# Context half of the second block's input projection as 18 unsplit jobs among the experts

## The chip, the cores and the metric

The kernel runs on one core of a Trainium2 chip. The metric is device time in microseconds (us) of one execution. Three runs of the kernel before took 1751.91, 1757.91 and 1760.03 us, median 1757.91. One more execution was recorded by the hardware profiler: 1757.54 us, with a span of 1755.8 us from its first to its last instruction.

## The reference

Two blocks follow each other on 256 tokens of width 1024. The first is a mixer with four branches and a mixture of 32 experts. The second is a transformer of two layers over the 256 tokens `x` and 256 context tokens `ctx`. What matters here is the first layer of the second block. Both token sets go through the same projection `w_in` after a scaling and shift that come from a condition; `x` is the output of the experts, the context is an input of the kernel:

```python
h  = x  * (1.0 + sc1)  + sh1
hc = xc * (1.0 + csc1) + csh1
qa, ka, va, qb, kb, vb = jnp.split(t @ w_in, EVEN_SPLITS, axis=-1)   # for t = h and t = hc
qa, ka = _rms_norm_2(qa, q_gain), _rms_norm_2(ka, k_gain)            # over heads of 64
```

The queries of `x` then attend to the keys of `x` and of the context, in 8 dense heads (`a`) and 8 heads with a neighbourhood bias (`b`); the queries of the context attend to the context alone. `x` also gets a rotary embedding on `qa` and `ka`; the context does not.

## The kernel before

Activations are kept with features on the 128 partitions and tokens along the free dimension, in 8 chunks of 128 features. Weights lie in one array `wall` as tiles of 128x1024 fp32 (512 KB), in the order in which TensorE needs them. SyncE (SP) issues one DMA per tile, waits for the slot's earlier tile to be free before each, and goes through all tiles in one queue.

*Two forms of product.* In the split form (`split_sum`, L1045) a weight tile `w` is divided by ScalarE into a rounded high part `w_hi` (L1906) and by VectorE into the rest `w_lo` (L2459), both fp32r; the activations too. A product is then three fp32r matmuls. Three split tiles are kept (`SPLIT_RING`), so tile n+3 can be split once tile n is used up. In the plain form one fp32 matmul takes the tile as it is; the trace shows it as two records (two LDWEIGHTS and two MATMUL). Everything after the experts is split.

*The expert stage* (428 to 666 us). 47 blocks of 32 token slots run one after the other: 32 experts and 15 extra blocks for experts with more tokens (`moe_blocks`). TensorE does for block n: up products (`moe_up`, L1646), the scatter of block n-2 (`moe_scatter`, L1682), a transpose (`moe_turn`, L1658) and the down products of block n-1 (`moe_down`, L1666). Each expert has six weight tiles, used unsplit. They go through 21 slots: 6 of the ring and 15 "far" slots in other buffers (`FAR_ROUTED, FAR_LOW, FAR_SPARE, FAR_TURNED = 4, 4, 3, 4`). From tile 144 on (`CTX_TILE`) only 12 slots are used (`moe_slots`), because the context takes the place of others. ScalarE evicts, VectorE multiplies and makes selections, GpSimd copies the tokens of each block (L974).

*The context before.* GpSimd loads the context to `XC[:, :, 256:512]` ahead of routing (L913). In blocks 38 to 45 ScalarE scales one chunk a block and rounds it (`context_high`, L2031), VectorE takes the rest (`context_low`, L2608), so that the split context lies beside the split `x` when the norm of the experts' output is done.

*The projection* (683.8 to 798.3 us). After that norm (`layer_norm("b")` on ScalarE and VectorE, `norm_sums("b")` on TensorE) TensorE runs the jobs of `L0_ORDER` on 512 columns, `x` and context together, with 18 weight tiles: jobs 0 to 4 queries and key of the `a` heads, 5 their values (by token, 128 columns at a time), 6 to 9 queries and 10 to 13 keys of the `b` heads, then four tiles of values. Among them stand sums of squares (`qms`) for the norm over heads and the rotation (`rope0`). ScalarE evicts each job (L2309) and squares; VectorE makes the means (L3101), reciprocals (L3108), scalings (L3110) and the rope (L3114 to L3117), with its splits of weight tiles in between in a fixed order. TensorE waits for all of it, and for the mask of the neighbourhood bias (`na_masked`), before `attention("att2")`.

*The bias.* `na_bias` is read by 32 DMAs of GpSimd (L958), issued between the context's load and the routing; VectorE adds the mask in blocks 16 to 23.

*The modulation.* `modulation("b")` and `("c")`, four small VectorE operations each (L2895 to L2902), run in expert block 2.

## Time and profile before

| | |
|---|---|
| median of three runs | 1757.91 us |
| profiled execution: its time, its span | 1757.54 us, 1755.8 us |
| TensorE matmuls (PE) busy | 1634.1 us, 93% |
| weight loads (PEld, beside PE) | 1308.5 us, 75% |
| VectorE (DVE), ScalarE (ACT), GpSimd (POOL) busy | 919.2, 707.3, 194.2 us |
| share of the chain that ended last on PE | 85% |
| DMA | 302.00 MB, mean 172 GB/s; 374 to 408 GB/s in the expert stage |

In rows of engines a line gives the engine, the line of the kernel, the operation, output and inputs by name with shapes, the count (x), and in brackets the idle time before it with what ended that. PEclk is the granted share of TensorE's clock. A wait "<- issue" is one in which the profile shows no event that the engine waited for.

### The profile page before, as it was taken

How to read it: one execution, taken by the hardware profiler on the slowest of the kernel's cores; microseconds unless marked ns; L12 is line 12 of the kernel's file. 1: busy time of each engine (PE TensorE's matmuls, PEld its weight loads, DVE VectorE, ACT ScalarE, POOL GpSimd, SP SyncE). 2: the span in 40 equal slices, each digit the busy share in tenths (PEclk: the TensorE clock that was granted, in tenths of full speed). 3: DMA queues.
4: the chain of work that ended last, by engine and by line, in shares of the span. 5: the costliest groups of instructions: out<-in, count | busy, mean ns of one | idle time of the engine just before them, and what ended most of it. 6: DMA issues, size and time to landing. Idle time of an engine off the chain costs nothing.

```text
span 1755.8 us, 36512 instructions
## 1 busy us (share of the span) xinstructions
PE 1634.1 (93%) x14589; PEld 1308.5 (75%) x14589; DVE 919.2 (52%) x1733; ACT 707.3 (40%) x1379; POOL 194.2 (11%) x288
## 2 busy tenths in 40 slices
PE   8998999887878888999999999999999999989997
PEld 6775788875665665886675888888885877869997
DVE  4422524776333334285756555345535655568685
ACT  4211325543111134227745333233335555655455
POOL 0020010040000001003423000000013002220001
PEclk9999999898999999999999999999999999999999
DMA  6598534478999995220015322222225430255552
GB/s 247 204 246 299 201 108 157 144 210 274 374 407 408 371 362 222 78 85 25 1 60 207 130 96 90 103 84 97 95 97 213 138 118 13 85 195 189 180 193 73
DMA packets 84416, 302.00 MB, mean 172 GB/s; under 512 B 10080, under 2 KB 12128, under 8 KB 84128
## 3 DMA queue, kind: packets, MB, share of 16 engines
q1 hardware_dynamic: 80144, 288.92, 45.7%
q0 software_dynamic: 2736, 7.35, 1.7%
q10 hardware_dynamic: 1376, 3.47, 0.5%
q8 instruction: 117, 1.92, 0.4%
q14 instruction: 43, 0.35, 0.1%
HBM read 345.56 MB, written 3.15 MB: 199 GB/s over the span
## 4 chain that ended last, share of the span: by engine, by line
PE 85%; DVE 6%; issue 4%; DMA 2%; ACT 2%; ACTq 0%; POOL 0%; POOLq 0%; SPq 0%; DVEq 0%
PE bank L1048 48%; PE bank L1004 23%; PE bank L1646 5%; PE bank L1666 3%; PE bank L1072 2%; PE bank L1682 2%; DMA ring<-wall 2%; PE bank L1658 1%; DVE w_lo L2459 0%; DVE SV L2507 0%; DVE BIG L2700 0%; DVE bank L2506 0%; DMA par<-params 0%; ACT w_hi L1906 0%; DMA XC<-xin 0%
## 5 line engine op out<-in xcount | busy, mean ns | idle before, releaser
L1048 PE MATMUL bank<-BIG_f32r,w_hi 128*128 128x256 f32 (+1 forms) x2208 | 545.7, 336 | 4.6 <-DVE w_lo L2459 2.6
L1048 PEld LDWEIGHTS bank<-BIG_f32r,w_hi 128*128 128x128 f32 x2208 | 375.6, 188 | 61.5 <-issue 14.9
L2459 DVE TENSOR_TENSOR w_lo<-ring,w_hi 128x1024 fp32r<-128x1024 f32 x216 | 267.2, 1248 | 219.4 <-ACT w_hi L1906 218.1
L1048 PE MATMUL bank<-BIG_f32r,w_lo 128*128 128x256 f32 (+1 forms) x1136 | 381.7, 336 | 0.0
L1906 ACT ACTIVATE w_hi<-ring 128x1024 fp32r<-128x1024 f32 x216 | 225.0, 1052 | 159.4 <-PE bank L1048 152.9
L1048 PE MATMUL bank<-AR_f32r,w_hi 128*128 128x256 f32 (+1 forms) x968 | 249.1, 339 | 2.2 <-DVE w_lo L2459 2.2
L1048 PEld LDWEIGHTS bank<-BIG_f32r,w_lo 128*128 128x128 f32 x1136 | 214.3, 189 | 24.8 <-issue 0.7
L1048 PEld LDWEIGHTS bank<-AR_f32r,w_hi 128*128 128x128 f32 x968 | 166.3, 189 | 26.2 <-issue 6.6
L1004 PE MATMUL bank<-XC,ring 128*128 128x256 f32 x656 | 148.0, 384 | 5.5 <-DMA XC<-xin 5.0
L1048 PE MATMUL bank<-AR_f32r,w_lo 128*128 128x256 f32 (+1 forms) x440 | 145.9, 332 | 0.0
L1004 PEld LDWEIGHTS bank<-XC,ring 128*128 128x128 f32 x656 | 125.3, 192 | 24.2 <-DMA ring<-wall 4.9
L890 POOL TENSOR_SCALAR BIG<-con,SV 128x128 f32<-128x128 f32 x112 | 70.4, 641 | 473.1 <-DVE SV L2513 460.3
L2507 DVE TENSOR_REDUCE SV<-bank 128x1 f32<-128x512 f32 (+1 forms) x112 | 60.4, 572 | 95.6 <-PE bank L1004 95.0
L1048 PEld LDWEIGHTS bank<-AR_f32r,w_lo 128*128 128x128 f32 x440 | 83.2, 189 | 9.7 <-issue 0.7
L1934 ACT ACTIVATE BIG<-bank,SV 128x512 f32<-128x512 f32 (+1 forms) x112 | 66.0, 596 | 59.6 <-DVE SV L2507 59.6
L1004 PE MATMUL bank<-BIG,con 128*32 128x64 f32 (+4 forms) x762 | 68.0, 286 | 9.2 <-DVE BIG L2949 3.9
L2366 ACT ACTIVATE AR<-bank 128x512 f32<-128x512 f32 (+1 forms) x44 | 21.7, 492 | 119.8 <-PE bank L1048 119.8
L3185 DVE TENSOR_SCALAR AR<-AR,par 128x512 f32<-128x512 f32 (+1 forms) x44 | 21.2, 481 | 84.9 <-ACT AR L2366 84.5
L3066 DVE TENSOR_TENSOR AR<-AR,bank 128x64 f32<-128x64 f32 x47 | 10.4, 222 | 101.6 <-ACT AR L2272 101.6
L1072 PEld LDWEIGHTS bank<-con,BIG 128*128 128x128 f32 x354 | 39.6, 143 | 28.0 <-issue 16.9
L1004 PEld LDWEIGHTS bank<-BIG,con 128*32 128x32 f32 (+2 forms) x762 | 36.4, 128 | 32.3 <-issue 21.0
L924 POOL TENSOR_TENSOR lnst<-BIG 128x512 f32<-128x512 f32 (+1 forms) x4 | 4.1, 1015 | 504.1 <-DVE BIG L3159 481.3
(406 smaller groups left out, 2312.3 us busy)
## 6 DMA issues: line engine op xcount, KB each, us to landing
ring<-wall SPq DMA_DIRECT2D x423, 512.0 KB, 4.3
BIG<-wall SPq DMA_DIRECT2D x93, 512.0 KB, 11.2
w_extra<-wall ACTq DMA_DIRECT2D x15, 2048.0 KB
w_extra<-wall ACTq DMA_DIRECT2D x15, 1024.0 KB
AR<-wall SPq DMA_DIRECT2D x10, 512.0 KB, 10.1
con<-wall SPq DMA_DIRECT2D x10, 512.0 KB, 10.9
lnst<-wall SPq DMA_DIRECT2D x7, 512.0 KB, 12.9
BIG<-t_rows POOLq DMA_DIRECT2D x16, 128.0 KB, 12.8
```

The source lines that it names most:

```text
L890: nc.gpsimd.tensor_scalar(diag[:, (2 * p + q) % 4, :], c_("ident"), SV[:, 80 + 2 * (p % 4) + q:81 + 2 * (p % 4) + q], None, ALU.mult)\
L1004: ins = nc.tensor.matmul(o, lhsT, rhs, start=start, stop=stop, **kw)
L1048: ins = nc.tensor.matmul(o, l, r, start=start and n == 0, stop=stop and n == 2, **kw)
L1072: note(nc.tensor.transpose(o, i, ident), done)
L1646: ins = nc.tensor.matmul(ps[0][32 * g:32 * g + 32, 0:P], Xb[:, n % 2, k, :], w[:, c0:c0 + P], start=k == 0, stop=k == KC - 1, tile_positio ...
L1666: ins = nc.tensor.matmul(ps[2][32 * g:32 * g + 32, 0:S], m_hT[:, n % 2, k, :], w[:, g * S:(g + 1) * S], start=k == 0, stop=k == 1, tile_po ...
L1682: ins = nc.tensor.matmul(ps[4 + g][:, c * S:(c + 1) * S], y_parts[r, part, c * P:(c + 1) * P], m_selT[r, n % 2, :], start=n == 0 and c == ...
L1906: f(w_hi[:, i % SPLIT_RING, :], ring[:, t % RING, :], ACT.Copy).then_inc(w_high, 1)
L1934: frees(f(Pb[:, u % NP, 0:nk], bank(act, (st, "S", t, q))[:, 0:nk], ACT.Exp, bias=SV[:, u % 4:u % 4 + 1], accum_out=SV[:, 8 + u % 4:9 + u ...
L2366: frees(f(gp[:, j % 2, 0:ns, 1:S + 1], b[:, 0:n].rearrange("p (a b) -> p a b", a=ns), ACT.Copy), (f"l{l}g", j))
L2459: V.tensor_tensor(w_lo[:, i % SPLIT_RING, :], ring[:, t % RING, :], w_hi[:, i % SPLIT_RING, :].bitcast(F32), ALU.subtract).then_inc(w_spli ...
L2507: tell(V.tensor_reduce(SV[:, u % 4:u % 4 + 1], b[:, 0:pairs[t][q]["nk"]], AX.X, ALU.max, negate=True), "att_negmax")
```

## The change

The context half leaves the projection. The projection's weights are in `wall` twice now: 18 tiles more (`ctx_part`) go with the experts' stream, one after the up tiles of each of 18 blocks.

- GpSimd scales the context right after its load, once the jobs that use that buffer before are evicted, into `hc` (fp32, not split). For this VectorE runs `modulation("b")` ahead of the first norm.
- In blocks 2, 4, ..., 36 TensorE runs `context_block(j)` between the transpose and the down products: 8 plain products of 256 columns, or 16 of 128 columns for the five jobs by token (j = 5 and j >= 14). ScalarE evicts each job (`context_out`) behind that block's Silu.
- Squares (VectorE, block 37), their sums (TensorE, blocks 38, 40, 42) and reciprocals (VectorE, blocks 39 to 45) of the context follow in the experts; two square roots stand in `layer_norm("b")` on ScalarE, the scalings beside those of `x` on VectorE.
- The projection, its evictions, means, reciprocals and scalings run on 256 columns.
- Attention has keys and values in two buffers, so scores over 512 keys are two products of 256.
- `FAR_LOW` is 2, so there are 19 slots, all used to the end, the last 13 tiles in far slots only. The load of `na_bias` moves behind the experts on GpSimd's queue, and GpSimd adds the mask.

```diff
-CTX_FROM = 38
+CTX_BLOCKS = 18
+MOE_TILES = 6 * (EXPERTS - 1) + CTX_BLOCKS
+CTX_BESIDE = {2 + 2 * j: j for j in range(CTX_BLOCKS)}
+CTX_SQUARED = 37
+CTX_SUMS = {38 + 2 * j: j for j in range(3)}
+CTX_RECIP = {39: 0, 41: 1, 43: 2, 44: 3, 45: 4}
...
             items += [(b, q) for q in range(4)]
+        if i in CTX_BESIDE:
+            items.append(("ctx", CTX_BESIDE[i]))
...
-FAR_ROUTED, FAR_LOW, FAR_SPARE, FAR_TURNED = 4, 4, 3, 4
+FAR_ROUTED, FAR_LOW, FAR_SPARE, FAR_TURNED = 4, 2, 3, 4
...
-        q = min(to_the_end if i >= CTX_TILE else held, key=lambda q: held[q])
+        q = min((q for q in held if q >= RING or i < MOE_TILES - FAR), key=lambda q: held[q])
...
             gp_.dma_start(XC[:, :, S:2 * S], ctxin.rearrange("k p t -> p k t")).then_inc(sem("ctx_in"), 16)
+            gp_.wait_ge(sem("ctx_in"), 16)
+            gp_.wait_ge(sem("mods"), 1)
+            for h in range(4):
+                b, use = job[("out1", h)]
+                gp_.wait_ge(bank_ready[b], use)
+            for k in range(KC):
+                nc.gpsimd.tensor_scalar(hc[:, k, :], XC[:, k, S:2 * S], SC1[:, 0, 0, k, 1:2], MOD[:, 0, k, 1:2],
+                                        ALU.mult, ALU.add).then_inc(sem("ctx_hidden"), 1)
...
             new_x("b")
+            gp_.wait_ge(sem("moe_out"), MOE_BLOCKS)
+            gp_.wait_ge(sem("na_rows"), 16)
+            for h in range(8):
...
+                        gp_.dma_start(dst, src).then_inc(sem("na_bias"), 16)
+            gp_.wait_ge(sem("na_bias"), 16 * 32)
+            for h in range(8):
+                nc.gpsimd.tensor_tensor(na_bias[:, h, :, :], na_bias[:, h, :, :], bc(c_("na_mask"), 2), ALU.add)\
+                    .then_inc(sem("na_masked"), 1)
...
+                        for c in range(pairs[t][0]["nk"] // S if st != "att3" else 0):
+                            for q, s in enumerate(pairs[t]):
+                                last = c == s["nk"] // S - 1
+                                mm(bs[q][:, c * S:(c + 1) * S], s["q"], s["k"][c], True, not on_pe(s),
+                                   (st, "S", t, q) if last and not on_pe(s) else None)
...
+            def context_block(j):
+                w = tile("moe", tile_at["ctx", j])
+                if j:
+                    pe.wait_ge(sem("ctx_block_out"), j)
+                else:
+                    pe.wait_ge(sem("ctx_hidden"), KC)
+                by_token = j == 5 or j >= 14
+                for t in range(2 if by_token else 1):
+                    ts = slice(t * P, (t + 1) * P)
+                    for k in range(KC):
+                        cs = slice(k * P, (k + 1) * P)
+                        if by_token:
+                            ins = nc.tensor.matmul(ps[3][:, ts], hc[:, k, ts], w[:, cs], start=k == 0, stop=k == KC - 1)
+                        else:
+                            ins = nc.tensor.matmul(ps[3][:, 0:S], w[:, cs], hc[:, k, :], start=k == 0, stop=k == KC - 1)
...
                 if n < MOE_BLOCKS:
                     moe_turn(n)
+                if n in CTX_BESIDE:
+                    context_block(CTX_BESIDE[n])
+                if n in CTX_SUMS:
+                    context_sums(CTX_SUMS[n])
                 if 1 <= n <= MOE_BLOCKS:
                     moe_down(n - 1)
             norm_sums("b")
-            x = in_split(512)
-            pe.wait_ge(sem("ctx_split"), KC)
-            split_pair([("l0in", 0), ("l0in", 1)], "l0in", 0, x, [open_(("l0in", n)) for n in range(2)], 0)
+            x = in_split(S)
+            split_pair([("l0in", 0), ("l0in", 1)], "l0in", 0, x, [open_(("l0in", n))[:, 0:S] for n in range(2)], 0)
...
+            def context_out(j):
+                act.wait_ge(sem("ctx_block"), j + 1)
...
+                f(o, b, ACT.Copy, scale=HEAD_SCALE if 6 <= j < 10 else 1.0).then_inc(sem("ctx_block_out"), 1)
...
+            evacuated(dve, "mods")
+            modulation("b")
             step(V.memset(iota, 1.0))
...
                 step(V.scalar_tensor_tensor(Q0[:, m, :], Q0[:, m, :], g, tq[:, m, :], ALU.mult, ALU.mult), "q0_normed")
+                if m == 0:
+                    dve.wait_ge(sem("ctx_rms"), 2)
+                tell(V.scalar_tensor_tensor(Q0c[:, m, :], Q0c[:, m, :], g, tqc[:, m, :], ALU.mult, ALU.mult), "ctx_normed")
```

## Rows read from the trace of the kernel before

**Rows 1.** the page: span and busy time of the engines.

```profile
span 1755.8 us, 36512 instructions
...
PE 1634.1 (93%) x14589; PEld 1308.5 (75%) x14589; DVE 919.2 (52%) x1733; ACT 707.3 (40%) x1379; POOL 194.2 (11%) x288
```

**Rows 2.** windows: us, busy us and records of each engine, PEclk, DMA share, GB/s.

```profile
480.00:600.00 120.00, 97.28 (x2305) 73.44 (x2299) 43.26 (x126) 21.12 (x71) 9.88 (x23) 0.96 1.03 407
...
683.80:798.30 114.50, 113.47 (x534) 91.92 (x533) 53.20 (x56) 34.71 (x48) 0.00 (x0) 1.00 0.28 101
...
100.00:113.00 13.00, 13.00 (x167) 1.00 1.03 192
```

**Rows 3.** chain that ended last, 655 to 800: start us, us, what.

```profile
676.64 6.11 DMA ring<-wall
...
733.52 39.20 PE bank L1048 x168
```

**Rows 4.** waits of PE, 428 to 665: total us, times, longest us.

```profile
PE bank L1646 <- issue: 19.9, 16, 1.5
PE bank L1682 <- issue: 9.9, 5, 2.5
PE bank L1666 <- issue: 6.0, 5, 1.9
...
PE bank L1646 <- DMA w_extra<-wall: 2.0, 1, 2.0
```

**Rows 5.** DMA, 480 to 600: packets and MB; KB and us to landing.

```profile
q8 instruction: 18, 0.29, 1.0%
...
ring<-wall SPq DMA_DIRECT2D x30, 512.0 KB, 12.2
```

**Rows 6.** weight loads in time, experts and first block: start, us, idle before.

```profile
459.94 0.55 PEld L1682 LDWEIGHTS bank<-AR_f32r 32*128 32x128 f32 x16 [0.20 <-issue]
...
463.63 0.54 PEld L1682 LDWEIGHTS bank<-AR_f32r 32*128 32x128 f32 x16 [0.20 <-issue]
...
114.66 0.30 PEld L1004 LDWEIGHTS bank<-AR 64*64 64x64 f32 x6 [1.60 <-issue]
```

**Rows 7.** pace of products: plain fp32 in time, split L1048 by windows.

```profile
25.05 10.63 PE L1004 MATMUL bank<-XC,ring 128*128 128x256 f32 x48 [0.50 <-ACT AR L2114]
...
340.00:360.00 20.00, 20.00 (x171) 20.00 (x170) 1.00 0.58 194
...
730.00:770.00 40.00, 37.05 (x158) 29.70 (x159) 1.00 0.22 78
714.00:723.00 9.00, 9.00 (x83) 9.00 (x82) 1.00 0.17 60
```

**Rows 8.** VectorE in the projection, in time.

```profile
745.90 3.35 DVE L3108 RECIPROCAL BIG<-BIG 128x512 f32<-128x512 f32 x1 [3.94 <-ACT BIG L2293]
749.29 0.75 DVE L3110 SCALAR_TENSOR_TENSOR AR<-AR,par,BIG 128x512 f32<-128x512 f32 x1
750.07 1.23 DVE L2459 TENSOR_TENSOR w_lo<-ring,w_hi 128x1024 fp32r<-128x1024 f32 x1
```

**Rows 9.** GpSimd ahead of the experts, in time; its DMAs.

```profile
373.88 19.68 POOL L958 DMA_DIRECT2D AR<-na_rows  x32
409.87 1.33 POOL L961 TENSOR_TENSOR AR<-con,AR 128x512 f32<-128x512 f32 x1 [16.31 <-DVE AR L3004]
...
AR<-na_rows POOLq DMA_DIRECT2D x32, 64.0 KB, 7.8
```

**Rows 10.** attention of layer 0 on PE, in time.

```profile
803.57 1.09 PE L1072 MATMUL bank<-con,BIG 128*128 128x128 f32 x8
...
805.84 0.70 PE L1004 MATMUL bank<-AR 64*128 64x256 f32 x4
...
810.75 1.13 PE L1004 MATMUL bank<-AR 64*128 64x512 f32 x4
```

**Rows 11.** modulation on VectorE, in time.

```profile
441.03 0.17 DVE L2895 TENSOR_SCALAR SC<-MOD 128x16 f32<-128x16 f32 x1
```

More of the change, by code:

```diff
@@ L179, in stream_plan @@
     assert len(early) == len(IN_BLOCKS) + 4 * KC + ADA // P + 2 * KC
-    moe = {("moe", n): len(early) + n for n in range(6 * (EXPERTS - 1))}
+    moe = {("moe", n): len(early) + n for n in range(MOE_TILES)}
     after = {item: len(early) + len(moe) + i for i, item in enumerate(late_stream())}
@@ L737, in build @@
             + [("l0in", m) for m in range(7, 14)] + [("rope0", m) for m in range(5)] \
-            + [("l0vals", t) for t in range(4)]
+            + [("l0vals", t) for t in range(2)]
         add(*L0_ORDER)
@@ L1722, in _ @@
                     w = tile("l0in", n)
-                    for t in range(4):
+                    for t in range(2):
                         ts = slice(t * P, (t + 1) * P)
@@ L1726, in _ @@
                             cs = slice(k * P, (k + 1) * P)
-                            last = t == 3 and k == KC - 1
+                            last = t == 1 and k == KC - 1
                             split_sum(b[:, ts], (x[0][:, k, ts], x[1][:, k, ts]), (w[0][:, cs], w[1][:, cs]),
@@ L1736, in _ @@
                 cs = slice((k % 2) * 512, (k % 2 + 1) * 512)
-                for t in range(4):
+                for t in range(2):
                     ts = slice(t * P, (t + 1) * P)
@@ L1742, in _ @@
             pe.wait_ge(sem("q0_roped"), 5)
-            for t in range(4):
+            pe.wait_ge(sem("ctx_normed"), 5)
+            for t in range(2):
                 evacuated(pe, ("l0vals", t))
@@ L3424, in lay_out @@
     after["l1out"] = tiles(blocks(v["l1_w_out_2"]))
-    wall = np.concatenate([first_part, experts, np.stack([after[stage][n] for stage, n in late_stream()])])
+    ctx_part = np.concatenate([after["l0in"][:14], tiles(blocks(v["l0_w_in_2"][:, 1792:]))])
+    wall = np.concatenate([first_part, experts, ctx_part, np.stack([after[stage][n] for stage, n in late_stream()])])
     assert wall.shape[0] == stream_plan()[2] + 6, (wall.shape, stream_plan()[2])
```

150 lines of the change are left out of this document (77 added, 73 removed).

## The prediction

> **What bounds the kernel now.** I began with the page: TensorE is busy for 93% of a span of 1755.8 us [rows 1]. The profiled execution took 1757.54 us, so 1.74 us lie around its span; the median of the three timed runs is 1757.91 us, 0.37 us away. The sum below is made on 1757.54.
>
> Then the view by windows, for the two stages that the change touches [rows 2]. The input projection of the second block (683.80 to 798.30 us) has TensorE busy for 113.47 of 114.50 us at full granted clock, DMA at 0.28: it is made of matmuls, and the chain of waits says the same (39.20 us in one piece of split matmuls) [rows 3]. What is taken off TensorE there is gained until another engine is late.
>
> The expert stage (428 to 665.6 us) looks different: between 480 and 600 us TensorE is busy for 97.28 of 120 us and the DMA engines are full, at 407 GB/s [rows 2]. The question is who makes TensorE wait. The wait list answers that it waited for a weight transfer once, 2.0 us; the other long ones are called "issue": 16 waits of 19.9 us in all before the up products, 5 of 9.9 before the scatter, 5 of 6.0 before the down products, together 35.8 us in 26, none over 2.5 [rows 4]. The median tile takes 12.2 us to land [rows 5], while 21 slots at 1.28 us a tile (0.524 MB at 407 GB/s) are 27 us: tiles lie ready for some 14 us. So the stream is full but not late.
>
> What the issue waits are follows from a count. In 120 us the instruction queue q8 moved 18 packets [rows 5], while TensorE ran 2305 matmul and 2299 weight-load records [rows 2]: 256 records a packet. Pieces of that size are 36 in the stage (47 blocks of 196 records), against 26 pauses; where none falls, blocks follow one another at 3.69 us (459.94, 463.63 us) against 237.6/47 = 5.06 us on average [rows 6]. So TensorE drains its queue at the end of each piece of program and then stands. Long records cover this: the projection has no such pause in 114.5 us. A pause needs short records just ahead of it, not a piece run quickly: at 114.66 us there is one of 1.60 us after a run of small 64x64 products, in a stretch where 256 records take some 10 us (167 matmuls and as many loads in 13 us) [rows 2, 6].
>
> **The change, part by part.** *Context jobs in the expert stage.* 13 jobs have the weight block stationary and 256 context columns moving, in plain fp32: 8 products, two records each. Such records run at 10.63 us for 48 [rows 7], or 0.218 us each without the tail of the last, so 16 x 0.218 = 3.5 us a job, 45.3 us in all. Five jobs (1 and the last 4 values) are by token: 16 products of 128 columns, 32 records. The nearest row is the split token job, 83 records of 128 columns in 9.00 us = 0.108 us [rows 7]; the transposes of attention give the upper bound, 8 in 1.09 us = 0.136 [rows 10]. That is 3.5 to 4.4 us a job; I take the lower, the same product form, 17.5 us. The five sums of squares are 10 records of 0.218 = 2.2 us. Together 65 us of TensorE time.
>
> How much of it fills pauses? (a) The one wait for weights, 2.0 us [rows 4], is for the first reload of an extra expert, in the up products of block 3; the first job comes just before: minus 2. (b) The fetch pauses: they average 35.8/26 = 1.4 us and reach 2.5 us [rows 4]. I take the longest as the whole fetch, with nothing left in the queue; then queued short records normally cover about 1.1 us, an estimate of 60 records at 18 ns (3.69 us for the 196 records of a block). A pause goes if about 15 of these are context records of 0.11 or 0.22 us. A job of 32 or 64 records covers some 80 to 100 of the 256 places at which the end of a piece can fall: 0.35 to 0.4 of a pause per job, 18 x 0.38 x 1.4 = 9.6 us. But the jobs add 13 x 32 + 5 x 64 + 20 = 756 records, 3 pieces, some 3 us more of pauses. Net minus 6.5. Bounds: nothing hidden, to every job hiding one whole pause (25 us). The DMA is no new limit: 18 more tiles are 9.4 MB, 23.2 us at 407 GB/s, less than the stage grows; with 19 slots in place of 21 a tile still has 24 us for 12. VectorE's squares and reciprocals and ScalarE's copies lie in blocks where both are mostly idle (43.26 and 21.12 us busy of 120) [rows 2]; the copy stands ahead of the block's next eviction, which waits for later products anyway. SP issues 18 more transfers in the same queue. The projection's first tiles get ring slots earlier, but what TensorE waits for there (6.11 us of DMA in the chain) [rows 3] are modulation tiles, whose slots VectorE's splits free after the norm: 0. Expert stage: 65 - 2 - 6.5 = **+56.5 us**.
>
> *The projection, x alone.* Thirteen jobs of 24 products go from 512 to 256 columns: 37.05 us for 158 is 0.2345 us, 20.00 us for 171 is 0.117 us [rows 7], so 13 x 24 x 0.1175 = 36.7 us less. The token job loses half of 96 products of 0.108 us, 5.2 us; the values half of 96 of 0.2345 us (their width stays 512), 11.3 us; the five sums of squares half of 4.4 us, 2.2 us. That is 55.4 us. What is late next is VectorE. Over jobs 8 to 12 it has for each job one weight tile to split (1.23 us), one reciprocal (3.35 us for 512 columns, 1.7 for 256 as an estimate) and now two scalings (0.75 us for 512, some 0.45 each) [rows 8]: 3.85 us against 2.8 us of TensorE. Five times 1.05 less what the three split buffers hold, then the rope ahead of the last tiles: 4 us come back. If the reciprocal did not get shorter, 5.5 us a job, 8 us more. **-51 us**, bounds -55 and -43.
>
> *The bias of the neighbourhood attention.* Its 32 transfers leave GpSimd's queue ahead of routing (19.68 us of issuing, all waited out before 409.87 us) and go behind the second norm; the mask goes from VectorE to GpSimd [rows 9]. From x's arrival: 19.7 us, 7.8 us to land, 8 masks of at most 1.33 us = 38 us, while TensorE asks for it after some 63: hidden, with 25 us to spare. The 8 context scalings of GpSimd, at most 1.33 us each, start when the context has landed, some 380 us, and end before its next task at 409.87 us: hidden as well. If the cover failed, a late mask would hold all of attention; at 25 us too late it would undo half the gain.
>
> *Routing.* The first modulation moves ahead of the first norm, four VectorE operations of 0.17 us (0.2 with the step between) [rows 11], in a stretch where TensorE waits for VectorE: +0.8 us. Bounds 0 and 1.5.
>
> *Attention.* Scores over 512 keys become two products of 256. The two heads run beside each other: 1.13 us for four records of 512 and 0.70 us for four of 256 [rows 10]: 0.27 us for each of 16 pairs, at most 4.3 us, and nothing if the tails overlap. I take the middle: +2.
>
> Sum: 56.5 - 51 + 0.8 + 2 = +8.3, so 1757.5 + 8.3 = **1766 us**. The split form costs 0.35 us a block of 256 columns and the plain one 0.44: on TensorE alone the exchange loses, and the pauses must pay for the difference.
>
> **The rivals.** *The pauses take the jobs in (faster).* If a piece of program is fetched while the one before it runs, and the pause is only what the fetch takes longer than that piece, then any piece with a job in it (4.7 + 3.5 us) has no pause. 18 pauses of 1.4 us = 25 us go, 3 pieces come, and with them the half-pace stretches behind long pauses (a granted clock of 0.96 is 8% of 237 us at 1.2 GHz, worth 9 us). The stage then grows by 65 - 2 - 25 + 3 - 9 = 32 us, and with 48 us off elsewhere (51 less 0.8 and 2) the kernel comes to 1741 us. For it: no pause around 459.94 and 463.63 us, shortly after a slow piece. Against: the pause at 114.66 us behind a long piece. The Trainium skill, "Runtime: NRT & Kernel Launch", section "Instruction fetch mechanics", says that the sequencer fetches the next 256 instructions while it executes the current ones and that the crossing is mostly hidden; by that rule it goes this way. The trace bears out the 256, not the hiding: 35.8 us of pauses in this stage. Chance 0.2.
>
> *The stream sets the pace of the experts (faster).* Then 18 tiles cost 23.2 us and the products lie beside them: 1757.5 + 23.2 - 48 = 1733 us. For it: DMA full from 480 to 600 us. Against: one wait for weights in the whole stage [rows 4]. Chance 0.05.
>
> *VectorE takes over the projection (slower).* The place is jobs 8 to 12; it decides once VectorE needs clearly over 2.8 us a job, because reciprocals of 256 columns stay near 3.35 us or GpSimd's masks, due in the same microseconds, hold VectorE up. At 5.5 us a job it costs 8 us more: 1774 us. For it: VectorE already fills the gaps there, reciprocal, scaling and split end to end [rows 8]. Against: most VectorE times of these rows follow the columns. Chance 0.15.
>
> **How the numbers follow.** My forecast has 0.6, its own range 1756 to 1776 us. A measurement here tells about 0.5% (8.8 us) from no change; that is 1749 to 1767 us around the median. The forecast lies at the upper edge: of its 0.6 half is within, 0.28 above and 0.02 below. The faster rivals add 0.21 to faster and 0.04 to same, the slower one 0.13 to slower and 0.02 to same: faster 0.23, same 0.36, slower 0.41. Below, the range reaches to the first rival, 1739; above it takes the slower rival with nothing hidden in the experts (6.5 us more) and almost nothing off for the split of attention (2 us more): 1782 us.
>
> **What would show it.** The profile after should have 18 groups of 16 or 32 plain records in the expert stage, that stage longer by about 56 us, and pauses of 1.4 us still at most piece ends, q8 at 256 records a packet. From the last norm to attention some 63 us in place of 114.5, with VectorE's reciprocals at about 1.7 us and TensorE waiting a few microseconds for split weights from job 8. It is wrong if the stage grows by under 40 us (pauses gone), or if the projection takes over 70 us.

## The result, and the profile after

The changed kernel takes 1741.06 us (median of four, 1734.99 to 1742.12) against 1757.39 us (median of four) for the kernel before: ratio 0.9899, 95% interval 0.9868 to 0.9930. It is 16 us faster, where the forecast had it 8 us slower. The forecast was 1766 us; 1741 us is the time of the first rival, "the pauses take the jobs in". The profiled execution took 1740.14 us.

The page of the changed kernel, the lines that answer to [rows 1]:

```profile
span 1738.4 us, 37255 instructions
...
PE 1640.3 (94%) x14935; PEld 1334.0 (77%) x14935; DVE 918.1 (53%) x1731; ACT 701.6 (40%) x1381; POOL 211.1 (12%) x304
```

TensorE is busy 6 us more in a span that is 17 us shorter. Where, the windows show; the columns are those of [rows 2]: 120 us of the experts, the whole projection, the whole expert stage.

```profile
482.00:602.00 120.00, 113.45 (x2163) 89.99 (x2159) 32.87 (x102) 22.03 (x71) 8.60 (x20) 0.99 1.02 403
719.20:785.50 66.30, 60.38 (x439) 55.98 (x437) 47.60 (x61) 28.64 (x45) 31.50 (x40) 1.00 0.67 192
430.40:700.90 270.50, 251.34 (x4937) 199.43 (x4937) 88.86 (x252) 50.12 (x161) 19.63 (x46) 0.97 0.96 374
```

In the experts TensorE stood for 22.7 of 120 us before [rows 2] and stands for 6.6 now, with the DMA engines as full as before. The waits of TensorE in the whole stage (total us, times, longest), against [rows 4]:

```profile
PE bank L1669 <- issue: 5.8, 7, 1.3
PE bank L1705 <- issue: 3.4, 3, 2.1
...
PE bank L1727 <- issue: 2.9, 3, 1.7
...
PE bank L1669 <- DMA w_extra<-wall: 1.9, 1, 1.9
PE bank L1725 <- issue: 1.0, 1, 1.0
```

The issue waits are 13.1 us in 14; before they were 38.1 in 27 (the 35.8 in 26 of the prediction and one of 2.3 us before a transpose). Stage by stage:

| stage | before, us | after, us | difference | forecast |
|---|---|---|---|---|
| experts | 237.6 | 270.5 | +33.0 | +56.5 |
| second norm | 18.2 | 18.2 | 0 | 0 |
| projection | 114.5 | 66.3 | -48.2 | -51 |
| attention | 90.8 | 90.85 | 0 | +2 |
| attention's end to the end | 866.7 | 862.0 | -4.6 | 0 |

Some 2 us lie ahead of the experts, which start at 424.2 to 434.2 us in the runs below. The last line need not be the change's: in eight executions whose code behind the experts is that of the kernel before, the time from the experts' end to the end ran from 1084.9 to 1090.2 us, and the profiled execution of the kernel before stands at the long end.

### The profile page after: what moved, and what is told of

Its sections match the earlier page's. It is cut to its first block, busy times and chain, and to the rows that moved or that the text cites. A ratio compares the mean times of both kernels' runs of the same rounds, so it can differ in the third digit from the quotient of the medians.

```text
span 1738.4 us, 37255 instructions
## 1 busy us (share of the span) xinstructions
PE 1640.3 (94%) x14935; PEld 1334.0 (77%) x14935; DVE 918.1 (53%) x1731; ACT 701.6 (40%) x1381; POOL 211.1 (12%) x304
## 4 chain that ended last, share of the span: by engine, by line
PE 85%; DVE 8%; issue 3%; ACT 2%; DMA 2%; ACTq 0%; POOL 0%; POOLq 0%; DVEq 0%; SPq 0%
PE bank L1069 45%; PE bank L1025 24%; PE bank L1669 5%; PE bank L1689 3%; PE bank L1727 3%; PE bank L1093 2%; PE bank L1705 2%; DMA ring<-wall 1%; PE bank L1725 1%; DVE w_lo L2519 1%; PE bank L1681 1%; DVE BIG L3165 0%; DVE SV L2567 0%; DVE BIG L2753 0%; DVE bank L2566 0%
## 5 line engine op out<-in xcount | busy, mean ns | idle before, releaser
L1069 PE MATMUL bank<-BIG_f32r,w_hi 128*128 128x256 f32 (+1 forms) x2208 | 518.7, 325 | 8.5 <-DVE w_lo L2519 6.4
L1069 PEld LDWEIGHTS bank<-BIG_f32r,w_hi 128*128 128x128 f32 x2208 | 369.6, 189 | 55.8 <-issue 17.5
L1069 PE MATMUL bank<-BIG_f32r,w_lo 128*128 128x256 f32 (+1 forms) x1136 | 370.2, 326 | 0.0
L2534 DVE TENSOR_TENSOR AR_f32r<-bank,AR_f32r 128x256 fp32r<-128x256 f32 x47 | 20.0, 425 | 107.6 <-ACT AR_f32r L2319 107.6
L1025 PE MATMUL bank<-AR 64*64 64x64 f32 (+3 forms) x648 | 54.1, 300 | 7.1 <-DVE AR L3037 3.6
```

Source lines behind the costliest of these rows:

```text
L1025: ins = nc.tensor.matmul(o, lhsT, rhs, start=start, stop=stop, **kw)
L1069: ins = nc.tensor.matmul(o, l, r, start=start and n == 0, stop=stop and n == 2, **kw)
```

## The experiments

The stage of the experts decides, so most runs ask what makes TensorE stand there and what a context job costs. A piece of program is the 256 instructions that one packet of the instruction queue brings. Theories by letter, as the expectations have them: F, the forecast on record (a pause goes only if long records are the last ones of a piece of program); A, the sequencer stands at the piece's end and fetches only then, but a lead that long records have given it lasts to the end of the piece; B, the rival on record (the next piece is fetched while the present one runs, so that time of any kind hides it); C, the weight stream sets the pace. S came after the first runs: a piece costs its supply a fixed time of some 6.3 us, and TensorE's own time counts only where it is longer. S1 and S2 differ in whether that time comes from the weight stream or from the fetch itself; S1a and S1b in whether the fetch stands behind all that is queued or takes its turn.

| kernel | expert stage, us | issue waits, us in times |
|---|---|---|
| before | 237.6 | 38.1 in 27 |
| changed | 270.5 | 13.1 in 14 |
| changed, second execution | 270.8 | 15.4 in 16 |
| changed, one product a job | 257.9 | 18.3 in 14 |
| changed, one product and a wait a job | 271.2 | 7.9 in 7 (and 46.4 in the 18 made) |
| changed, jobs in halves | 268.1 | 12.3 in 15 |
| before + 18 jobs of 4 products | 241.3 | 28.1 in 25 |
| before + 18 jobs of 8 products | 241.2 | 17.8 in 16 |
| before + 18 jobs of 16 products | 258.1 | 7.9 in 7 |
| the same in 18 blocks running | 273.7 | 20.9 in 16 |
| before, weights hardly streamed | 182.6 | none |
| changed, weights hardly streamed | 246.6 | none |
| before, four tiles under way | 254.6 | 8.8 in 6 |
| before, six tiles under way | 237.6 | 39.2 in 27 |
| version | 263.6 | 10.7 in 13 |
| version, six tiles under way | 264.7 | 10.4 in 10 |

**One product a job.**

```
-                    for k in range(KC):
+                    for k in range(KC - 1, KC):
```

> The changed kernel with each of the 18 context jobs of the experts cut to its last product (two products in a job by token); seven eighths of the context products are left out, all tiles are still streamed and all results still copied out. Theories: (A) the jobs' products fill pauses of TensorE that would be there without them: the stage is 237.5 us before, the products that stay are some 18 x 0.45 = 8 us of long records and hide about as much, so the stage goes back to about 240 us (270.5 in the changed kernel), the issue waits rise from 13 us to about 30, and the kernel takes about 1711 us. (C) the 18 tiles more that are streamed set the pace: the stage stays near 262 us and TensorE waits for transfers, kernel near 1733 us. (F) the forecast on record, in which a product hides only what it hides as one of the last 60 records: the products cost nearly their own time, the stage falls to 270 - 53 = 217 us.

It took 1722.58 us. The stage fell to 257.9 us, not to A's 240 and far from F's 217; C's 262 is the nearest. A new wait had come:

```profile
PE bank L1669 <- DMA BIG<-wall: 13.5, 24, 1.0
PE bank L1669 <- issue: 8.6, 9, 1.6
PE bank L1705 <- issue: 7.0, 3, 3.0
PE bank L1669 <- DMA ring<-wall: 5.1, 9, 0.6
```

The first lines of the waits in this run: TensorE runs out of weights, as C has it, in many short waits. So with 18 tiles more the stream needs some 258 us, and the stage of the changed kernel lies 13 us above that. The stream doesn't set the changed kernel's pace, but it is close. As this floor lies above what A and F expected, the run doesn't decide between them.

**A wait in place of the products.**

```
+                    pe.wait_ge(sem("ctx_block_out"), CTX_BESIDE[n] + 1)
...
+                for _ in range(5):
+                    step(f(o, b, ACT.Copy, scale=HEAD_SCALE if 6 <= j < 10 else 1.0))
```

> As the run with one product a job, and behind each job TensorE stands until ScalarE has copied the result out six times in a row (about 3 to 4 us): the time of a job is spent, but as a wait and not as long products. Seven eighths of the context products are left out. (A) the fetch of the next piece of program begins only when the sequencer has come to the end of its piece, and what hides it is the work queued behind it; a wait leaves nothing queued: issue waits stay at 35 to 40 us as in the kernel before, and the stage is 237 + 18 x (wait + 0.4) us, with waits of 3.5 us about 307 us. (B) the rival on record, in which the next piece is fetched while the present one runs, however slowly it runs: a piece with a wait of 3.5 us in it has no pause, issue waits fall to about 13 us as in the changed kernel, and the stage is about 25 us shorter than under A, some 282 us.

The waits made were 2.6 us each:

```profile
PE bank L1689 <- issue: 27.3, 11, 2.6
PE bank L1689 <- ACT AR L2333: 20.4, 8, 2.6
PE bank L1669 <- issue: 4.6, 4, 1.9
...
PE bank L1705 <- issue: 2.0, 2, 1.7
```

The first two lines are those waits, 18 of 46.4 us in all, and one issue wait of 1.3 us at 661 us, behind the last job. With the last two lines 7.9 us are left of the others. TensorE stood idle for 46.4 us on purpose, and the stage took 271.2 us, as with the products. A falls in the form that it had: a wait hides a fetch as work does. B stands, and F falls with A. A wait isn't quite as good as work, though, as its stage shows:

```profile
432.10:703.30 271.20, 212.00 (x4615) 162.37 (x4615) 88.74 (x252) 84.72 (x251) 19.56 (x46) 0.90 0.95 372
```

The granted clock is 0.90 against 0.97 in the changed kernel: TensorE was busy for 48.5 us of this stage at 0.50, and for 13.5 us there.

**The jobs in halves.**

```
+                if n + 1 in CTX_BESIDE:
+                    context_block(CTX_BESIDE[n + 1], 0)
                 if n in CTX_BESIDE:
-                    context_block(CTX_BESIDE[n])
+                    context_block(CTX_BESIDE[n], 1)
```

> Each context job is cut into two halves (four chunks of the contraction each, or one half of the tokens each), the first in the block before, so that 36 blocks have 8 or 16 long records instead of 18 blocks with 16 or 32. Same products, same tiles. (A) the lead that a job gives lasts only to the end of its piece and is bounded by what the queue holds; halves of 1.75 us are still as long as a pause, and nearly every one of the 36 or so pieces now has one: issue waits fall from 13 us to about 5, stage about 262 us, kernel about 1733 us, ratio to the kernel before 0.986 (0.5% faster than the changed kernel). (B) a piece runs in 4.7 us and its fetch needs about 6.1: with 1.75 us more in every piece no pause is left, kernel about 1730 us. (F) the forecast on record: a half covers nearly as many places as a whole job (60 + 8 of 256 against 60 + 16), so pauses hidden nearly double, 8 us more are gained. No gain at all (within 2 us) would speak against all three and for a bound on the queue by the number of long records.

1740.66 us (six times), ratio 0.9903, interval 0.9881 to 0.9926: no gain, which none of the three expected. The stage is 2.4 us shorter, and the issue waits stayed at 12.3 us in 15. Up to 650 us they are 4.8 us, against 7.9 with whole jobs; behind the last job 7.5, against 5.1. So whole jobs in every second block already hide most of what can be hidden. The bound on the queue by the number of long records, which the expectation names for this case, no run here tests.

**Jobs that nobody reads, in the kernel before.** All else is the kernel before: no tiles, no copies. The number of products is 16, 4 and 8, and in the last of the four runs the blocks are 2 to 19.

```
+                if n in range(2, 37, 2):
+                    for _ in range(16):
+                        note(nc.tensor.matmul(ps[3][:, 0:P], ident, ident, start=True, stop=True), None)
```

> The kernel before, with nothing of the change, and in every second block of the experts (18 blocks) 16 plain products of 128 columns of constants into an unused bank, 32 records, about 3.7 us each: 66.6 us of TensorE time that nobody reads; no tile, no copy, no other engine. (A) and (B): 18 pauses of 1.4 us go, stage 237.5 + 66.6 - 25 = 279 us, issue waits 38 to about 13 us, kernel about 1799 us. (F) the forecast on record: 66.6 - 6.5, stage about 298 us, kernel about 1818 us. If the saving came from the other parts of the change (transfers, slots, ScalarE's copies), the stage would also be about 300 us.

1772.77 us. The stage of the kernel before, the same here, and the products made:

```profile
428.10:665.60 237.50, 193.43 (x4559) 145.23 (x4559) 85.94 (x263) 50.52 (x159) 19.59 (x46) 0.96 0.96 377
```

```profile
427.50:685.60 258.10, 244.10 (x5135) 202.38 (x5135) 85.97 (x263) 50.43 (x159) 19.54 (x46) 0.99 0.91 348
```

```profile
L1701 PE MATMUL bank<-con 128*128 128x128 f32 x576 | 67.4, 275 | 1.5 <-issue 1.5
```

The stage grew by 20.6 us for 67.4 us of products. That is better than A and B had it, and far from F. So the saving is there without the other parts of the change. The 46.8 us saved are 30.2 us of issue waits and 16.7 us by which the experts' own products are busy for less (193.4 us in the kernel before; 244.1 - 67.4 = 176.7 here). A part of the latter is TensorE's clock: it was busy for 19.6 us at a granted clock of 0.50 in the stage before and for 3.0 us here. At 0.50 it does about half as much (in the run of short products below 64 records in 3 us, and 116 at 0.99), so that is worth some 8 us, an estimate.

> The kernel before with 4 plain products of 128 columns of constants in every second block of the experts (18 blocks): 144 records, 16.8 us of TensorE time. The theory after the first runs, (S) supply: a piece of 256 records costs the program's supply about 6.3 us, its own issue and the fetch of the next one together, and TensorE's time counts only where it is longer than that; then only the 144 added records cost, 144/256 x 6.3 = 3.5 us, and the stage is 241 us (239 to 244). (F) the forecast on record, in which long records hide a pause only as the last of a piece: 16.8 less about 2.5, stage 252 us.

> The same with 8 such products a job: 288 records, 33.7 us of TensorE time. (S) supply: 288/256 x 6.3 = 7.1 us, stage 245 us (243 to 250, as the last blocks have no job and keep their pauses while the others come near to TensorE's own time). (F): 33.7 less about 4, stage 267 us. With the run of 16 products (+20.6 us for 67 us) the three make a curve: flat at first, then as steep as TensorE's time.

They took 1761.93 and 1755.68 us, with stages of 241.3 and 241.2 us: 17 and 34 us of products cost 3.7 us both, where F had 252 and 267 us. The curve is the one expected, flat and then steep. The price that S gives a record isn't: those expectations counted matmul records only, and the loads beside them count too, so that S would have asked 7 and 14 us. A fixed 6.3 us a piece falls.

> The same 18 jobs of 16 products as in the run that took 258.1 us, but in blocks 2 to 19, one in each, none afterwards. (S) with a queue that holds not much more than one piece: in the first 18 blocks a piece has far more TensorE time than it needs, the surplus is lost, and the 28 blocks behind keep the pace of the kernel before (5.06 us): 237.5 + 18 x (3.70 + 3.75 - 5.06) = 281 us. (F) and a clock that stays up through the stage because of the extra products would not mind where they stand as much: F 298 us in both places, the clock alone 258 us in both. Under S the place is worth 22 us.

1790.16 us, stage 273.7, which is 15.6 us worse than the same work spread out (S had 281, 22 us worse). The two parts of the stage, with and without jobs, by windows:

```profile
428.00:560.00 132.00, 128.72 (x2317) 113.85 (x2318) 33.10 (x105) 16.14 (x55) 8.73 (x21) 0.99 0.78 282
560.00:702.00 142.00, 118.11 (x2820) 89.86 (x2818) 53.31 (x158) 34.31 (x104) 11.12 (x26) 0.99 0.95 370
```

In the first part not one issue wait, and the DMA engines busy for 0.78; in the second 20.9 us of issue waits, and 0.95. That put the question that the next runs ask: do the pauses hang on TensorE's records at all, or on what the DMA engines have to do?

**Short products where the DMA engines are full, and where they are idle.**

```
+                if n in (20, 30):
+                    short_products(ps[3], 64)
...
+                        if st == "att2" and t == 4:
+                            for _ in range(128):
```

> The kernel before with runs of short plain products of constants, in the form of the up products (32 columns stationary, 128 moving, four groups of columns): 256 of them (512 records, two pieces) in block 20 and in block 30 of the experts, where the DMA engines are full, and 512 (1024 records, four pieces) in the fifth pair of the attention that follows the projection, where they move about 2 GB/s. What is told apart is why a piece of 256 short records costs 6.3 us where TensorE needs some 4.0 to 4.7. (S1) the fetch of the next piece waits among the weight transfers: then the pauses of about 1.4 to 2.1 us appear in the experts only, and in attention the 1024 records run through in about 16 to 19 us with pauses under 0.5 us. (S2) the fetch takes its 2.2 to 2.6 us by itself: pauses of the same size at each end of a piece in both places, attention's run about 24 to 26 us, kernel near 1757 + 2 x 12 + 25 = 1806 us (S1: about 1798).

The expectation leaves out the loads again: attention's run is 1024 matmul records and 1024 loads, eight pieces and not four, and the runs in the experts are four pieces each. It took 1814.87 us, above what either theory had. The run in block 20 and the run in attention, in time, then windows of both (last columns: granted clock, DMA share, GB/s):

```profile
535.56 3.70 PE L1647 MATMUL bank<-con 128*32 128x128 f32 x128 [1.50 <-issue]
541.75 11.08 PE L1647 MATMUL bank<-con 128*32 128x128 f32 x340 [2.50 <-issue]
...
844.78 26.93 PE L1245 MATMUL bank<-con 128*32 128x128 f32 x980
```

```profile
536.00:539.00 3.00, 3.00 (x120) 3.00 (x112) 0.00 (x0) 0.00 (x0) 0.00 (x0) 1.00 1.03 411
...
545.00:548.00 3.00, 3.00 (x116) 3.00 (x112) 0.00 (x0) 0.00 (x0) 0.00 (x0) 0.99 0.03 5
...
845.00:872.00 27.00, 27.00 (x982) 26.74 (x975) 0.00 (x0) 0.00 (x0) 0.00 (x0) 1.00 0.02 5
```

In attention eight pieces, a packet of the instruction queue every 3.56 us, run through without a pause. In block 20 a run of 128 matmul records and their loads, one piece, stands between two pauses of 1.50 and 2.50 us while the engines are full. Then the stream has no free slot left and stops (share 0.03), and 340 matmul records follow one another without a pause. In block 30 it is the same: pauses of 1.80 and 0.58 us, then 307 records without one. The same instructions, in the same stage, pause only while weights are streamed. S2 falls.

**The experts with hardly any stream.** Waits, transfers and products are all there, but most tiles move 64 of their 1024 columns.

```
+                    part = slice(0, 64 if in_moe and t >= moe0 + RING + FAR else TILE)
-                    sp.dma_start(slot(t), src).then_inc(w_ready[slot_at[t]], 16)
+                    sp.dma_start(slot(t)[:, part], src[:, part]).then_inc(w_ready[slot_at[t]], 16)
```

> The kernel before with 165 of the 186 expert tiles transferred only in their first 64 of 1024 columns (the rest of those weights is left out; every transfer, wait and product stays). (S1) a piece of program is fetched while the one before it runs, and what makes the fetch longer than the piece is that it shares the DMA engines with the weights: without the weights nearly all of the 38 us of issue waits go, the stage falls from 237.5 us to 190 to 200, kernel about 1715 us. (S2) the fetch by itself needs the 6.3 us a piece: stage 237, issue waits 38 us.

> The changed kernel with 185 of its 204 expert tiles transferred only in their first 64 columns (the rest of those weights is left out). (S1) there are no pauses that the context jobs could fill, and they cost what they take: stage 255 to 265 us, that is some 65 us more than the kernel before without its stream; with 48 us off in the projection the changed kernel is then slower than the kernel before by 15 to 20 us, by the same exchange that is 16 us faster with the stream. (S2) stage 270 us, pauses as before, still 33 us above the other kernel.

They took 1708.62 and 1711.99 us. The waits of TensorE in the kernel before without its stream, all of them:

```profile
PE bank L1647 <- POOL AR L975: 4.4, 1, 4.4
PE bank L1659 <- ACT AR L2271: 2.4, 4, 0.8
PE bank L1683 <- DVE AR_f32r L2475: 2.1, 2, 1.1
PE bank L1647 <- DMA w_extra<-wall: 2.0, 1, 2.0
```

The whole stage:

```profile
434.10:616.80 182.70, 175.84 (x4559) 136.57 (x4559) 86.09 (x264) 50.49 (x159) 19.63 (x46) 0.99 0.19 47
```

Not one issue wait: 38.1 us became none, and the stage 182.6 us. Both kernels from 480 to 600 us, the kernel before first:

```profile
480.00:600.00 120.00, 119.10 (x3125) 92.99 (x3128) 58.49 (x174) 33.22 (x107) 13.71 (x32) 1.00 0.16 36
```

```profile
480.00:600.00 120.00, 120.00 (x2349) 97.27 (x2349) 35.88 (x111) 23.97 (x78) 9.40 (x22) 1.00 0.14 31
```

Without the stream the context half costs 246.6 - 182.6 = 64.0 us, what the forecast's sum of products says (65; the products themselves were busy for longer, as the table below has it). The changed kernel is then not faster but 3.4 us slower, in one execution of each. That is less than the 15 to 20 us expected, since 10 us of it were lost or won ahead of the stage: the experts started at 434.2 us in the one and at 424.2 in the other, where the changed kernel otherwise starts them 2 us later.

**Fewer tiles under way.** Does the fetch stand behind everything that is queued? The edit is shown with four; a second run has six.

```
+                    if in_moe and t >= moe0 + RING + FAR:
+                        landed_in(sp, t - 4)
```

> The kernel before with one wait more in the weight stream of the experts: a tile's transfer is issued only when the fourth tile ahead of it has landed, so that at most four tiles (2 MB, 5.2 us at 407 GB/s) are under way in place of some nine (12.2 us from issue to landing). Nothing is left out. (S1a) the fetch stands behind all that is queued on the engines: it gets shorter by about half, the issue waits fall from 38 us to under 10, and the stage goes down to what the stream itself needs, some 220 us (89.5 MB at 407 GB/s); kernel about 1738 us. (S1b) the fetch takes its turn with the weights however many are queued: no change, stage 237 us. If four tiles don't keep the engines busy, TensorE waits for weights instead, and the stage gets longer.

1766.19 us, stage 254.6: few issue waits (8.8 us), but TensorE waits for weights, and such a wait hides a fetch too.

```profile
PE bank L1648 <- DMA ring<-wall: 14.8, 21, 1.8
PE bank L1648 <- DMA BIG<-wall: 10.9, 17, 1.2
PE bank L1648 <- issue: 4.7, 4, 1.9
PE bank L1684 <- issue: 4.1, 2, 2.4
```

> The kernel before with at most six expert tiles under way (a tile is issued when the sixth ahead of it has landed). With four under way the issue waits fell from 38.1 to 8.8 us, but the stream fell to 354 GB/s and TensorE waited 33 us for weights, and a wait of any kind hides a fetch, so that the cause of the fall stayed open. Six tiles are 3.1 MB, some 7.7 us at 407 GB/s. (S1a) the fetch stands behind what is queued: the stream keeps its 407 GB/s, issue waits about 15 to 20 us, stage 220 to 228 us, kernel about 1742 us. (S1b) the fetch takes its turn however many are queued: stage 237 us with 38 us of issue waits, or longer with waits for weights in place of some of them.

1754.54 us. Six tiles keep the stream full. 480 to 600 us in the run with six, and the time from issue to landing:

```profile
480.00:600.00 120.00, 97.08 (x2310) 72.83 (x2303) 43.76 (x128) 21.35 (x72) 10.30 (x24) 0.97 1.03 406
```

```profile
BIG<-wall SPq DMA_DIRECT2D x50, 512.0 KB, 7.6
```

A tile lands in 7.6 us after its issue instead of 12, the queue is shorter by a third, and the issue waits are 39.2 us in 27, the stage 237.6: nothing changed. S1a falls, S1b holds: what counts is that the engines are busy, not how much is queued.

**The masks on GpSimd.**

```
-                nc.gpsimd.tensor_tensor(na_bias[:, h, :, :], na_bias[:, h, :, :], bc(c_("na_mask"), 2), ALU.add)\
+                nc.gpsimd.tensor_tensor(na_bias[:, h, 0, 0:1], na_bias[:, h, 0, 0:1], c_("na_mask")[:, 0:1], ALU.add)\
```

> The changed kernel with the eight masks of the neighbourhood bias on GpSimd cut to one column each (the mask is left out of the bias). In the changed kernel they run from 747.6 to 760.2 us, and VectorE's operations of those microseconds are stretched (splits 1.95 and 2.30 us against 1.23). If this is what made the projection 66.3 us and not the 63.5 of the forecast, the projection takes about 63 us here and the kernel about 1738 us. If VectorE's own work was under-sized, it stays at 66 us.

1736.41 us. VectorE in the changed kernel and GpSimd beside it, then VectorE without the masks:

```profile
751.67 1.75 DVE L3165 RECIPROCAL BIG<-BIG 128x256 f32<-128x256 f32 x1 [0.24 <-ACT BIG L2354]
753.46 0.66 DVE L3167 SCALAR_TENSOR_TENSOR AR<-AR,par,BIG 128x256 f32<-128x256 f32 x1
754.15 1.41 DVE L3170 SCALAR_TENSOR_TENSOR AR<-AR,par,BIG 128x256 f32<-128x256 f32 x1
755.49 2.30 DVE L2519 TENSOR_TENSOR w_lo<-ring,w_hi 128x1024 fp32r<-128x1024 f32 x1
```

```profile
747.64 12.55 POOL L996 TENSOR_TENSOR AR<-AR,con 128x512 f32<-128x512 f32 x8 [9.48 <-DMA AR<-na_rows]
```

```profile
753.07 0.48 DVE L3167 SCALAR_TENSOR_TENSOR AR<-AR,par,BIG 128x256 f32<-128x256 f32 x1
753.59 0.49 DVE L3170 SCALAR_TENSOR_TENSOR AR<-AR,par,BIG 128x256 f32<-128x256 f32 x1
753.99 1.22 DVE L2519 TENSOR_TENSOR w_lo<-ring,w_hi 128x1024 fp32r<-128x1024 f32 x1
755.13 1.75 DVE L3165 RECIPROCAL BIG<-BIG 128x256 f32<-128x256 f32 x1
```

The reciprocal keeps its 1.75 us; scalings of 0.48 us become 0.66 and 1.41, splits of 1.22 become up to 2.30 beside a mask. From the projection's first product to the first reduction of attention the run without masks takes 64.7 us, the changed kernel 67.5: 2.8 us, all that the projection was longer than forecast.

**A version.** Three edits: the jobs 37/17 blocks apart, the masks two heads at a time, the context's scalings where VectorE waits.

```
-CTX_BESIDE = {2 + 2 * j: j for j in range(CTX_BLOCKS)}
+CTX_BESIDE = {2 + 37 * j // 17: j for j in range(CTX_BLOCKS)}
...
+                if h in (5, 7):
+                    masked((h - 5) // 2)
...
+            feed("l0in", 5)
+            for m in range(5):
+                tell(V.scalar_tensor_tensor(Q0c[:, m, :], Q0c[:, m, :], g, tqc[:, m, :], ALU.mult, ALU.mult), "ctx_normed")
```

> A version from the runs so far, with three edits of the changed kernel: the 18 context jobs stand 37/17 blocks apart instead of two, the last in block 39 instead of 36 (the sums and reciprocals behind it closer together); the masks of the neighbourhood bias are added two heads at a time, four of the eight before the last transfers have landed; and the five scalings of the context's queries and keys, which need nothing of x, run on VectorE behind the fifth weight split of the projection, where it waits for 3.6 us, and not between the reciprocals. Under the supply theory the pieces behind block 36, which have 5.1 us of pauses in the changed kernel, are half covered: stage 267 to 268 us instead of 270.5. The projection loses 5 x 0.48 = 2.4 us of VectorE and most of the 2.8 us that the masks cost: about 61 to 62 us instead of 66.3. Together about 7 us, kernel about 1734 us. If the reciprocals that now stand in the last blocks hold up the evictions there, the stage gains nothing; if the five scalings delay the sixth split, the projection gains 2.5 us only.

> The changed kernel again, unaltered, beside the version, so that both are compared on one chip: 1741 us by the times so far (1735 to 1742), and in its profile an expert stage of 270.5 us and a projection of 66.3 us; it also shows how much the stages behind attention, whose code is the same in all these kernels, differ between two executions.

On one chip the version takes 1732.33 us (six times, 1728.89 to 1737.42), ratio to the kernel before 0.9872 (0.9848 to 0.9896). The changed kernel takes 1740.88 us there, 0.9926 (0.9904 to 0.9949), with a stage of 270.8 us as before. The intervals don't meet: some 8 us better. The stage is 263.6 us, better than expected, and from the projection's first product to attention's first scaling it is 65.9 us against 70.6 and 70.9 in the two executions of the changed kernel. GpSimd in the version:

```profile
729.96 3.54 POOL L994 TENSOR_TENSOR AR<-AR,con 128x512 f32<-128x512 f32 x2
...
738.34 6.03 POOL L994 TENSOR_TENSOR AR<-AR,con 128x512 f32<-128x512 f32 x4
746.45 3.27 POOL L994 TENSOR_TENSOR AR<-AR,con 128x512 f32<-128x512 f32 x2 [2.08 <-DMA AR<-na_rows]
```

Six of the eight masks are done by 744.4 us, ahead of VectorE's chain of reciprocals, which begins at 748.3 us. What the masks and the scalings gave each wasn't separated.

> The version (jobs spread to block 39, masks two heads at a time, context scalings early; 1732 us) with at most six expert tiles under way. (S1a) its remaining 10.7 us of issue waits fall to about 5 and the stage from 263.6 to 258 us, which is what the stream of 18 tiles more needs (257.9 us in the run with one product a job); kernel 1727 us. (S1b) no gain, or a loss by waits for weights: 1732 to 1740 us.

1732.86 us (four times, ratio 0.9854, 0.9817 to 0.9891), stage 264.7: S1b again, nothing to be had.

## Why the prediction was wrong

**The step that failed** is (b) of the context jobs: how much of them fills fetch pauses. The prediction took the pause for a fetch that begins near the end of a piece and can be hidden only by long records right there, 0.38 of a pause for a job, 6.5 us net. It also put the experts' own products at no change, without a reason, where the first rival had 9 us for the clock. The stage grew by 33.0 us, under the 40 us that the prediction itself names as the sign that it is wrong. Measured:

| term | forecast | measured |
|---|---|---|
| TensorE time of jobs and sums | +65 | +71.1 busy (64.0 as the two runs without stream differ) |
| wait for the extra expert's weights | -2 | 0 (1.9 us remain) |
| issue waits | -6.5 | -25.0 |
| the experts' own products | 0 | -13.2 |
| expert stage | +56.5 | +33.0 |

The last measured term is the busy time of the stage less that of the jobs: 251.3 - 71.1 = 180.2 us against 193.4. The rows had this in them, and it was read the wrong way. The stage's pauses were counted beside a DMA share of 1.03 [rows 2], the projection had no pause at a share of 0.28, and the pause at 114.66 us, which spoke against the rival, stood at 1.03 again. The forecast explained all three by the length of the records alone. The runs show the other variable: with the same instructions pauses are there while weights stream and gone when they don't, and 38.1 us of them vanish with the stream.

**The rival that came true** had the mechanism: a piece is fetched while the one before it runs. The Trainium skill has it so, "Runtime: NRT & Kernel Launch", section "Instruction fetch mechanics": the sequencer fetches the next 256 instructions while it executes the current ones, and the crossing is mostly hidden. The runs bear out the overlap (a wait hides the fetch as work does) and put a condition to "mostly": no issue wait at all at a DMA share of 0.19, 38.1 us at 0.96.

That the rival's sum (+32) is so near to 33.0 is in part luck. The jobs took 6.1 us more than it said and the wait for the extra expert stayed, while the issue waits fell by 25.0 us and not by a net 22, and the experts' own products by 13.2 and not 9. And of the way to 1741 us some 4.6 lie behind attention, where no rival had anything. Why the 2 us wait for the extra expert stayed: by the code its transfer is released by the down products of the block, and the job stands ahead of them, so both move together:

```profile
440.75 3.62 PE L1727 MATMUL bank<-BIG 128*128 128x256 f32 x16
444.30 1.07 PE L1689 MATMUL bank<-w_extra,AR 128*32 128x256 f32 x16
447.32 3.35 PE L1669 MATMUL bank<-w_extra,AR 128*32 128x128 f32 x64 [1.95 <-DMA w_extra<-wall]
```

**The projection**: -48.2 of -51, inside its bounds. VectorE becomes the bound, with reciprocals of 1.75 us as estimated (1.7). The missing 2.8 us are the masks. "Hidden, with 25 us to spare" was true for TensorE, which doesn't ask for the bias before 785.5 us while the masks end at 760.2. It wasn't true for VectorE in the same microseconds. That was the second condition of the slower rival, which priced VectorE's delay at 8 us; it came to 2.8.

**The rest.** The norm, the hidden square roots and GpSimd's scalings cost nothing, as said. The two products a score cost nothing instead of 2 us. Routing's idle time ahead of the norm grew by 1.0 us (0.8). "The DMA is no new limit" held, but with some 13 us to spare.

Where the time of a fetch goes can be read from the packets of the instruction queue. With the stream, in the experts of the kernel before, the packet for the next piece begins 3.8 us (median of 37) after TensorE has entered a piece; without the stream 0.6 us, and in attention's run of short products 0.3 to 0.9. The packet itself takes about 1 us in either case, and TensorE enters the next piece some 2.5 us after the packet's start where it had to stand. So what the stream stretches is the time ahead of the packet. The two together are about what a piece takes (mean distance of the packets: 6.55 us in the kernel before, 6.30 in the run with 8 products a job).

What stays open: whether the packet is held up by the DMA engines themselves or by the memory that they read; and the larger part of the 13.2 us. TensorE was busy at a granted clock of 0.50 for 19.6 us of the stage before and for 13.5 us after, so that the clock is worth some 3 us of it, an estimate. The rest may be records that follow a pause, which no run shows.

## What to carry to other kernels

Where pauses called "issue" stand at even distances in the program, look at the DMA share in the same window before looking at the instructions: work put there is nearly free only as long as the stream is what makes TensorE stand and only up to about the length of the pauses (34 us of products cost 3.7 us, 67 us cost 20.6). It should be spread evenly over the pieces, and it costs its full time where the engines are idle. Price such an exchange twice, with the pauses and without them, and try the mechanism with work that nobody reads before the kernel is rebuilt around it. When work is hidden on GpSimd, ask what it does to VectorE's two-input operations in the same microseconds, not only when it is done.

## What the runs showed that was not expected

- TensorE's pauses stand at the ends of pieces only. In a count of all instructions of its queue from the start (matmuls, weight loads and waits for semaphores), all 25 issue waits over 1 us in the experts of the kernel before come within one instruction of 193 modulo 256, from instruction 7361 to 15553, and each ends 2.2 to 2.7 us after a packet of the instruction queue began. So do the seven that are left in the changed kernel.
- The fetch of a piece depends on how busy the DMA engines are, not on how much is queued: 256 short records every 3.56 us without a pause at a share of 0.02; pauses of 1.50 and 2.50 us around such a piece at 1.03; 38.1 and 39.2 us in 27 whether a tile lands 12.2 or 7.6 us after its issue.
- TensorE can stand idle on purpose for 46.4 us in the experts, in 18 waits, and the stage takes no longer than with products in their place (271.2 and 270.5 us).
- A mask on GpSimd stretches a scaling of VectorE from 0.48 to 1.41 us and a split from 1.22 to 2.30, while a reciprocal keeps its 1.75 us.
